# Sample attention with keys and values sent for separately and squares in a scratch, and weight units taken chunk by chunk behind a norm

## The edit

1. `unit` takes two forms. With `norm` the chunks run outside and the two tiles inside. Without, it first takes all products with `wH`, as soon as `hi_done` says that this is there, and then all with `wL` behind `lo_done`.
2. `sequence` takes `kv`, 0 for keys and 1 for values, and sends them apart, each into its half of the same buffers: 18 DMAs for a sequence, the pages' with 128 KB, rows of 1 KB. SP's half of pair 1 goes out when the compression has come to `cmp_pe` 6, no longer behind the prompt's attention (`o_placed` 8). Keys of pairs 2 and 3 go out when the squares and transposes of the pair that had the buffer are done (`keys_read`), values after `s_pv` as before. `Vp`, `Wo`, `Oo` and `stat` lie elsewhere, where `spread` lies too, so that its load moves behind `o_placed` 8.
3. ACT writes the squares into two scratch buffers (`sqt`; `S` and `PTs` for pair 0), in six parts, straight from the landed keys; DVE sums each and raises `s_summed`. `roots` comes ahead of the last chunk's copies, `take_roots` at the end. The compressed branch is weighed for all four pairs ahead of the loop (`weigh_compressed`, `compressed_output` into `Oc4`), and `gather` takes 4 blocks in place of 6 and adds `Oc4`.
4. POOL's fill of `cP` and the diagonals wait for `h_ready` 16, the end of norm 1's `h`.

```diff
@@ -436,16 +440,27 @@
...
+        def squared(i, n):
+
+            if i > 0:
+                return sqt[n % 2][:, :, :]
+            return S[:, 0:1024].rearrange("p (n c) -> p n c", n=4) if n % 2 == 0 else PTs[:, 0:8, :].rearrange("p (n b) q -> p n (b q)", n=4)
...
+        def sequence(eng, b, kv):
...
             for j in range(8):
                 page = eng.value_load(ptab[0:1, 8 * b + j:8 * b + j + 1], min_val=0, max_val=cache.shape[0] - 1)
-                eng.dma_start(kvp[i][b2][:, j], cache[bass.ds(page, 1), :, 0].rearrange("i p v g d -> (i p) v (g d)")
-                              ).then_inc(kv_landed[i][j // 4] if b2 == 0 else kv_pooled[i], 16)
-            eng.dma_start(kvw[i][b2][:, :, :, :], a["state_win_kv"][0, b].rearrange("(n p) v g d -> p n v (g d)", p=P)
-                          ).then_inc(kv_landed[i][2] if b2 == 0 else kv_pooled[i], 16)
+                eng.dma_start(kvp[i][b2][:, j, kv, :], cache[bass.ds(page, 1), :, 0, kv].rearrange("i p g d -> (i p) (g d)")
+                              ).then_inc(kv_landed[i][b2][kv], 16)
+            eng.dma_start(kvw[i][b2][:, :, kv, :], a["state_win_kv"][0, b, :, kv].rearrange("(n p) g d -> p n (g d)", p=P)
+                          ).then_inc(kv_landed[i][b2][kv], 16)
+
+        def keys_read(eng, i):
+
+            eng.wait_ge(s_sq, 6 * i + 6)
+            eng.wait_ge(s_turned, turn_slot("keys", i, 11) + 1)
...
@@ -539,13 +554,16 @@
...
                 sp.wait_ge(laid, 6)
-                sequence(sp, 0)
-                sp.wait_ge(o_placed, 8)
-                sequence(sp, 2)
-                sp.wait_ge(s_pv, 1)
-                sequence(sp, 4)
-                sp.wait_ge(s_pv, 3)
-                sequence(sp, 6)
+                for kv in range(2):
+                    sequence(sp, 0, kv)
+                sp.wait_ge(cmp_pe, 6)
+                for kv in range(2):
+                    sequence(sp, 2, kv)
+                for i in range(2):
+                    keys_read(sp, i)
+                    sequence(sp, 4 + 2 * i, 0)
+                    sp.wait_ge(s_pv, 2 * i + 1)
+                    sequence(sp, 4 + 2 * i, 1)
...
@@ -992,27 +1012,37 @@
...
-                def square_keys(i, c):
-
-                    for b2 in range(2):
...
-                        k = (kvp[i % 2][b2][:, 4 * c:4 * c + 4] if c < 2 else kvw[i % 2][b2][:, 0:4])[:, :, 0, :]
-                        nc.scalar.activation(k, k, ACT.Square).then_inc(s_sq, 1)
+                def square_keys(i, n):
+
+                    c, b2 = divmod(n, 2)
+                    if n < 2:
+                        act.wait_ge(kv_landed[i % 2][b2][0], 144 * (i // 2 + 1))
+                    else:
+                        act.wait_ge(s_summed, 6 * i + n - 1)
+                    if i == 1 and n == 0:
+                        act.wait_ge(s_small, 3)
+                    k = (kvp[i % 2][b2][:, 4 * c:4 * c + 4] if c < 2 else kvw[i % 2][b2][:, 0:4])[:, :, 0, :]
+                    nc.scalar.activation(squared(i, n), k, ACT.Square).then_inc(s_sq, 1)
...
                 def roots(i):
 
                     act.wait_ge(s_var, 2 * i + 1)
                     nc.scalar.activation(kss3[:, 1, :], kss3[:, 0, :], ACT.Sqrt).then_inc(s_root, 1)
                     nc.scalar.preload_act_table(ACT.Exp)
-                    m = turn_slot("roots", i)
-                    act.wait_ge(s_turned, m + 1)
-                    nc.scalar.activation(rT[:, :], ps[0:96, 4 + m % 2, 0:P], ACT.Copy).then_inc(s_taken, 1)
...
@@ -1036,40 +1066,46 @@
...
                 for i in range(4):
                     if i < 3:
+                        square_keys(i + 1, 0)
+                        square_keys(i + 1, 1)
                         take_keys(i + 1, 0)
-                        exps_of(i, 0)
-                        square_keys(i + 1, 0)
-                        take_weights(i, 0)
+                    exps_of(i, 0)
+                    if i < 3:
+                        square_keys(i + 1, 2)
+                        square_keys(i + 1, 3)
+                    take_weights(i, 0)
+                    if i < 3:
                         take_keys(i + 1, 1)
-                        exps_of(i, 1)
-                        square_keys(i + 1, 1)
-                        for k in range(1, 4):
-                            take_weights(i, k)
+                    exps_of(i, 1)
+                    if i < 3:
+                        square_keys(i + 1, 4)
+                        square_keys(i + 1, 5)
+                    for k in range(1, 4):
+                        take_weights(i, k)
+                    if i < 3:
+                        roots(i + 1)
                         take_keys(i + 1, 2)
-                        square_keys(i + 1, 2)
                         keep_scores(i + 1)
-                        roots(i + 1)
-                    else:
-                        exps_of(i, 0)
-                        take_weights(i, 0)
-                        exps_of(i, 1)
-                        for k in range(1, 4):
-                            take_weights(i, k)
+                        take_roots(i + 1)
...
@@ -1588,19 +1626,27 @@
...
+                def sum_squares_of(i, n):
+
+                    c, b2 = divmod(n, 2)
+                    dve.wait_ge(s_sq, 6 * i + n + 1)
+                    nc.vector.tensor_reduce(kss3[:, 0, :].rearrange("p (n b g) -> p n b g", n=12, b=2)[:, 4 * c:4 * c + 4, b2, :],
+                                            squared(i, n).rearrange("p n (g d) -> p n g d", d=HD), AX.X, ALU.add).then_inc(s_summed, 1)
...
@@ -1628,12 +1674,16 @@
...
                     normalise(i, 2)
+                    if i < 3:
+                        sum_squares_of(i + 1, 0)
...
@@ -1642,6 +1692,8 @@
...
                     nc.vector.tensor_scalar(smallS[:, 4:5], smallS[:, 8:9], -1.0, None, ALU.mult).then_inc(s_max, 1)
+                    if i < 3:
+                        sum_squares_of(i + 1, 1)
...
@@ -1684,19 +1737,21 @@
...
-                variance(0, reduce_squares(0, 2))
+                variance(0)
                 invert_roots(0)
+                compressed_output()
                 for i in range(4):
                     softmax(i)
                     if i < 3:
-                        reduce_squares(i + 1, 0)
+                        sum_squares_of(i + 1, 2)
+                        sum_squares_of(i + 1, 3)
                     ready = factors(i)
                     if i < 3:
-                        reduce_squares(i + 1, 1)
-                        variance(i + 1, reduce_squares(i + 1, 2))
+                        sum_squares_of(i + 1, 4)
+                        sum_squares_of(i + 1, 5)
+                        variance(i + 1)
+                        invert_roots(i + 1)
                     gather(i, ready)
-                    if i < 3:
-                        invert_roots(i + 1)
...
@@ -1764,14 +1819,23 @@
...
-                pe.wait_ge(lo_done, n + 3)
-                for t in range(2):
+                if norm is not None:
+                    pe.wait_ge(lo_done, n + 3)
                     for k in range(k0, k1):
-                        if norm is not None and t == 0:
-
-                            pe.wait_ge(h_ready, KD * norm + k + 1)
-                        mm = product(banks + t, parity, (k - k0) * UW + t * P, H[:, k, :], L[:, k, :],
-                                     first and k == k0, last and k == k1 - 1)
+
+                        pe.wait_ge(h_ready, KD * norm + k + 1)
+                        for t in range(2):
+                            mm = product(banks + t, parity, (k - k0) * UW + t * P, H[:, k, :], L[:, k, :],
+                                         first and k == k0, last and k == k1 - 1)
+                else:
+                    blocks = [(t, k, (k - k0) * UW + t * P) for t in range(2) for k in range(k0, k1)]
+                    pe.wait_ge(hi_done, n + 1)
+                    for t, k, c in blocks:
+                        nc.tensor.matmul(ps[:, banks + t, 0:T], wH[parity][:, c:c + P], L[:, k, :], start=first and k == k0, stop=False)
+                        nc.tensor.matmul(ps[:, banks + t, 0:T], wH[parity][:, c:c + P], H[:, k, :], start=False, stop=False)
+                    pe.wait_ge(lo_done, n + 3)
+                    for t, k, c in blocks:
+                        mm = nc.tensor.matmul(ps[:, banks + t, 0:T], wL[parity][:, c:c + P], H[:, k, :], start=False, stop=last and k == k1 - 1)
...
@@ -2255,30 +2332,33 @@
...
+                weigh_compressed()
                 for i in range(4):
                     spread_roots(i, 0)
                     spread_roots(i, 1)
                     if i < 3:
-                        turn_keys(i + 1, 0)
+                        turn_keys(i + 1, 0, 0)
                     spread_roots(i, 2)
                     if i < 3:
+                        turn_keys(i + 1, 0, 1)
                         score_keys(i + 1, 0)
                     turn_weights(i, 0)
                     if i < 3:
-                        turn_keys(i + 1, 1)
```

(18 more changed lines are left out.)

156 lines of the change are left out of this document (93 added, 63 removed).

## What the kernel has to compute

```python
def modulate(x, g, shift, scale):
    return rmsnorm(x, g) * (1 + scale) + shift
def ffn_half(x, g, shift, scale, gate, w1, w2):
    a, b = jnp.split(modulate(x, g, shift, scale) @ w1, 2, axis=-1)
    return x + 0.5 * gate * ((jax.nn.silu(a) * b) @ w2)
def nsa_mix(h, past_cmp, past_sel, win_buf, q_start, w_in, w_out, qn_g, kn_g, pe, w1, w2, table):
    ...
    kc = rmsnorm(compress(cmp_full[:, :, 0], pe[0], w1[0], w2[0]), kn_g)
    vc = compress(cmp_full[:, :, 1], pe[1], w1[1], w2[1])
    o_cmp, p_cmp = cmp_attend(q, kc, vc, q_pos, table)
    idx, valid = select_blocks(p_cmp, q_pos, kc.shape[1], nsb)
    kb = to_blocks(rmsnorm(sel_full[:, :, 0], kn_g))
    vb = to_blocks(sel_full[:, :, 1])
    o_sel = selected_branch(q, kb, vb, idx, valid, q_pos, table)
    ...
        o_win = window_attend(q[:, None], rmsnorm(ctx[:, :, 0], kn_g)[:, None], ctx[:, :, 1][:, None],
                              q_pos[None], k_pos, table)[:, 0]
    o = gates[:, :, 0] * o_cmp + gates[:, :, 1] * o_sel + gates[:, :, 2] * o_win
```

## The kernel as it stood

| | us |
|---|---|
| median of 3 runs | 1815.81 |
| lowest, highest | 1815.66, 1824.41 |
| profiled execution | 1821.91 |
| its span | 1820.2 |

### Profiler output for the unedited kernel

The page is one execution under the profiler, slowest core; times in us unless marked ns, Lnnn a source line. Parts: engine busy times, 40 slices in busy tenths (PEclk is TensorE's granted clock), DMA queues, the critical chain, the costliest instruction groups (busy, mean ns, idle before and its releaser), DMA issues.

```text
span 1820.2 us, 31024 instructions
## 1 busy us (share of the span) xinstructions
PE 1613.7 (89%) x11896; PEld 1454.3 (80%) x11896; DVE 826.3 (45%) x1185; ACT 701.9 (39%) x866; POOL 168.0 (9%) x287
## 2 busy tenths in 40 slices
PE   4799999898799999799999798999986665799997
PEld 1499988796699998599999697888865444799997
DVE  0344443676454443354443432344266445554442
ACT  1333332341333333333333233565366455333332
POOL 6000000623020000000000001222211110000000
PEclk9699999899899999899999699999889887899999
DMA  9677677442266667766645453344443431345443
GB/s 259 212 233 226 221 240 247 127 147 69 88 206 228 207 217 246 231 198 218 209 158 163 141 162 83 81 114 130 184 152 140 139 139 47 116 141 165 163 146 104
DMA packets 261704, 304.74 MB, mean 167 GB/s; under 512 B 8793, under 2 KB 244417, under 8 KB 261496
## 3 DMA queue, kind: packets, MB, share of 16 engines
q1 hardware_dynamic: 253584, 274.96, 47.3%
q0 software_dynamic: 8048, 28.77, 4.6%
HBM read 300.51 MB, written 11.92 MB: 172 GB/s over the span
## 4 chain that ended last, share of the span: by engine, by line
PE 76%; DVE 9%; DMA 6%; ACT 5%; issue 2%; SPq 0%; POOLq 0%; POOL 0%; DVEq 0%; ACTq 0%
PE ps L1761 18%; PE ps L1763 17%; PE ps L1762 17%; PE ps L1986 7%; PE ps L1784 4%; DMA raw<-in_ffn_w_dram 3%; PE ps L1970 2%; DMA ada<-in_ada_w_dram 1%; DVE wL L1146 1%; ACT wH L739 1%; DMA kvw<-in_state_win_kv_dram 1%; PE ps L1799 1%; PE ps L2083 1%; PE ps L2157 1%; PE ps L1792 1%
## 5 line engine op out<-in xcount | busy, mean ns | idle before, releaser
L1761 PE MATMUL ps<-hH,wL 128*128 128x288 f32 x1824 | 558.2, 306 | 30.6 <-DVE hL L1203 12.2
L1146 DVE TENSOR_TENSOR wL<-raw,wH 128x2048 fp32r<-128x2048 f32 (+2 forms) x176 | 365.1, 2074 | 420.6 <-ACT wH L739 420.6
L739 ACT ACTIVATE wH<-raw 128x2048 fp32r<-128x2048 f32 (+2 forms) x176 | 306.2, 1740 | 640.7 <-PE ps L1763 528.1
L1762 PE MATMUL ps<-hL,wH 128*128 128x288 f32 x1824 | 545.8, 299 | 0.0
L1763 PE MATMUL ps<-hH,wH 128*128 128x288 f32 x1824 | 544.0, 298 | 0.0
L1761 PEld LDWEIGHTS ps<-hH,wL 128*128 128x128 f32 x1824 | 348.6, 191 | 53.3 <-issue 29.2
L1762 PEld LDWEIGHTS ps<-hL,wH 128*128 128x128 f32 x1824 | 350.6, 192 | 0.2
L1763 PEld LDWEIGHTS ps<-hH,wH 128*128 128x128 f32 x1824 | 350.7, 192 | 0.0
L1761 PE MATMUL ps<-hidH,wL 128*128 128x288 f32 x704 | 213.0, 303 | 9.0 <-DVE wL L1146 9.0
L1762 PE MATMUL ps<-hidL,wH 128*128 128x288 f32 x704 | 208.4, 296 | 0.0
L1763 PE MATMUL ps<-hidH,wH 128*128 128x288 f32 x704 | 208.0, 295 | 0.0
(11 more groups left out here) (366 smaller groups left out, 1683.5 us busy)
## 6 DMA issues: line engine op xcount, KB each, us to landing
raw<-in_ffn_w_dram SPq DMA_DIRECT2D x88, 1024.0 KB, 5.1
ada<-in_ada_w_dram SPq DMA_DIRECT2D x72, 1024.0 KB, 5.2
raw<-in_ffn_w_dram SPq DMA_DIRECT2D x32, 768.0 KB, 4.4
raw<-in_ffn_w_dram SPq DMA_DIRECT2D x32, 640.0 KB, 5.6
craw<-in_cache_cmp_kv_dram SPq DMA_DIRECT2D x64, 256.0 KB, 3.5
raw<-in_nsa_w_in_dram SPq DMA_DIRECT2D x10, 1024.0 KB, 5.3
raw<-in_even_w_in_dram SPq DMA_DIRECT2D x8, 1024.0 KB, 5.5
kvp<-in_cache_sel_kv_dram SPq DMA_DIRECT2D x32, 256.0 KB, 5.8
```

Of the source, the lines that this page charges most:

```text
L739: nc.scalar.activation(wH[parity][:, 0:k * UW], raw[parity][:, 0:k * UW], ACT.Copy).then_inc(hi_done, 1)
L1146: nc.vector.tensor_tensor(wL[parity][:, 0:k * UW], raw[parity][:, 0:k * UW], wH[parity][:, 0:k * UW].bitcast(F32), ALU.subtract).then_inc( ...
L1761: nc.tensor.matmul(o, l_, rhsH, start=first, stop=False)
L1762: nc.tensor.matmul(o, h, rhsL, start=False, stop=False)
```

## On the chip

Faster: a run takes 2.8% less time than it did.

| | us |
|---|---|
| before, median of three of the four runs beside it (lowest, highest) | 1815.81 (1815.66, 1824.41) |
| after, median of 4 runs (lowest, highest) | 1767.34 (1764.97, 1771.67) |
| ratio after to before (95% interval) | 0.972 (0.969 to 0.975) |
| profiled execution after, its span | 1766.63, 1764.9 |

The fourth run of before took 3919.13 us, in a slow state of the chip, and is left out. The ratio is that of the mean times. On the 1815.8 us of the prediction it makes 1765 us, 51 us less, with an interval of 45 to 56; forecast were 46 us and 1770. The profiled executions differ by 55.3 us (1821.91 and 1766.63). The forecast held, in its size too, but some of its terms were off, and one of its causes was wrong.

A forecast was written before the change was run, and what follows sets the result against it. TensorE, busy 89% of the span, was taken as the bound, with time in its idle and half-clock stretches. 7.9 + 7.0 + 18.9 + 11.6 + 0.6 = 46.0 us off the 1815.8 median gave 1770 us, range 1756 to 1790.

The forecast's parts named there:

- Units without norm: FFN second-matrix matmuls: taking `wH` products first removes TensorE's idle time behind `lower`, 7.9 us of 9.0.
- Norm units: First units behind norms: each chunk feeds 6 matmuls, so TensorE no longer starves; 7.0 us in sum, norm 1 giving 4.2.
- start late enough that 48 matmuls bound them already: First units of norms 2 and 5: 48 matmuls already set their length, so only 0.2 us gained each.
- POOL's release: Norm 1: diagonals moved behind `h_ready` take POOL out of DVE's way; the unit starts about 0.75 us sooner.
- The tail: Second part of a sample-attention iteration: 8.6 us in place of 13.64, so 5.0 us less in each of three.
- The head: First part of a sample-attention iteration, 19.32 us: window exponentials start sooner, 1.3 us less in each of three.
- the clock rises as well: Rival: attention heads at full clock save 2.9 us each, 11.6 in four, 57.6 in all, 1758 us; chance 0.14.
- The waits for keys: Sample attention: keys sent earlier and apart from values remove TensorE's two waits for key transfers, 11.6 us.
- my 3.6 us: Time left for pair 3's keys: about 28 us until they are turned, against issues of some 21 us and landing.
- late keys: Rival: 128 KB DMAs at half rate make 14 us of stall at pair 3, 1784 us; chance 0.10.
- The refilled round trips: Rival: ACT-TensorE hand-overs in the attention leave the tail 0.7 and head 0.3 us, 1786 us; chance 0.17.
- Dearer matmuls: Rival: new order in units without norm hides weight loads less well; 13.3 ns each makes 1838 us; chance 0.03.

The follow-up runs named there:

- x3: The kernel before with only the high-part-first form of units without norm: 1814.12 us, ratio 0.996.
- x4: The kernel after with POOL's fill and diagonals released as before, by `sq_done` 8: 1766.16 us, ratio 0.970 to before.
- x7: The kernel after with ACT's table loads and root behind the last `KT` copies, root's copy before the scores' copy: 1762.53 us, ratio 0.968 to before.
- x5: The kernel after with the keys of pairs 2 and 3 sent only behind `s_pv`, still apart from values: 1796.16 us, ratio 0.986 to before.
- x6: The kernel after with keys and values in one DMA again, sent behind `s_pv`: 1805.1 us, ratio 0.990 to before.
- the four corners: Three iterations, keys late or early: squares in place 111.4 us (before), 101.1 (x10); squares in scratch with new order 113.2 (x6), 75.5 (after).
- x1: The kernel before with the new `unit` alone, both forms, POOL's diagonals released as before: 1804.28 us, ratio 0.990.
- x2: The kernel after with the old `unit` and POOL's wait as before, so the attention's change alone: 1784.25 us, ratio 0.979 to before.
- x12: The kernel after run once more, unchanged, beside x13 on one chip: 1765.32 us, ratio 0.971 to before.
- x13: x7 run once more, beside x12 on one chip: 1762.17 us, ratio 0.968 to before.
- x10: The kernel before, squares in place, with keys and values sent apart and keys of pairs 2 and 3 sent early: 1804.7 us, ratio 0.992.
- x11: x7 with four moves of work on DVE and TensorE to shorten the attention's iteration: 1766.47 us, ratio 0.972 to before.
- x8: The kernel before with 24 unread transposes of the identity in TensorE's wait for `kss`, pairs 1 to 3: 1821.61 us, ratio 1.000.

## Looking back

### Why the prediction was right, and where it was not

- **Units without norm, 7.9 us: right.** The group's idle time went from 9.0 to 0.9, x3 alone gives 7.6 (its interval is 3 to 12). The eight gaps behind `lower` were all of it.
- **Norm units, 7.0 us: right in sum for the wrong reason in one part.** The five units and norm 1's start give 7.7. I had 1.3, 1.1 and twice 0.2 for norms 0, 3, 2 and 5; they are 0.8, 0.6, 0.3 and 1.7. Norm 5 is off most: its clock rose while the chunks still came, so that fewer than 48 matmuls ran at half clock (0.67 before, 0.81 after), which my step "start late enough that 48 matmuls bound them already" had left out. Norm 1's unit is 8.67 us long, 8.8 was said, and it starts 1.1 us sooner, 0.75 was said: 4.4 us in all for my 4.2, where my own figures (12.1 - 8.8 + 0.75) make 4.1. But that POOL's release brings this is refuted by x4.
- **The tail, 5.0 us each: right to 0.1 us**, 8.59 for 8.6. The place I gave to the roots' order in it was not needed; without it the tail is 7.59 (x7).
- **The head, 1.3 us each: the mis-sized term.** It is 16.4 us in the second iteration, not 18.0. 18.0 had a share of half clock in it, and there is none: the rows of the three iterations say 1.00. This is the rival "the clock rises as well", which I priced at 2.9 for each of four heads and gave 0.14: its premise came true. From x5 and x6 the clock is worth 1.3 to 2.4 us an iteration, and the 1.6 by which the head was missed lies in it.
- **The waits for keys, 11.6 us: right**, there is none in after. The slack was overrated. The window of pair 3's odd sequence is issued at 1438.91 and lands at 1443.80; ACT squares from 1444.92, since squares now come first, ahead of the transposes on which I had reckoned my 3.6 us. 1.1 us are left. The DMAs of 128 KB do cost something, for which I took 0: the values of pair 2 and the keys of pair 3, as many bytes as a pair has, take from 1419.23 to 1443.80, 24.6 us for 6.3 MB or 256 GB/s, against 19.6 us and 320 GB/s before. The issues pace them: the last of a queue's 18 is out at 1436.95 on SP and 1438.91 on POOL, one in 1.04 and 1.13 us, and lands within 4.9 us, where the last one in before took 10.2. The 5 us are covered, so the case of late keys did not come. The Trainium skill, DMA: Bandwidth & Descriptors, section Bandwidth, points the right way with its rule on small transfers, but its 138 GB/s for one of 64 KB is far below what many of 128 KB on two queues reach in these rows, and the over 40 us that it would make were 24.6.
- **The refilled round trips** did not come: ACT's `KT` copies waited 50.5 us for TensorE over the whole sample attention before, and wait 9.2 us after.
- **Dearer matmuls** did not come: 753 in 100 us, 752 in the corresponding 100 us of before.
- What I did not see is that the terms of the attention are not a sum: the table of the four corners. The total was right because all of the change was made. From the first scores of the sample attention to the end, the kernel is 39 us shorter, not 31.

### What to carry to other kernels

When two waits stand one behind the other, a wait for an engine and then one for a transfer, read what each is worth alone before adding them. Here removing the first, or raising the clock ahead of the second, only moved the time into the second (113.2 and 114.9 us for 111.4), while removing the second alone paid almost its length (10.3 of 11.6); once it was gone the first paid 25.6. So begin with the one that ends last. Products that need only the first half of an operand can be run ahead of the others at no cost in pitch, and where a producer comes chunk by chunk, give each chunk all the work that waits for it. After such a change look at what was moved ahead along with it: the roots' early place cost 1 us an iteration, which one exchange of lines gave back (x7).

### What the runs showed of the hardware

- POOL and DVE beside each other settled into a fixed turn in norm 1, one operation each (0.58 us a pair, DVE's operations 0.66 us) or two of DVE's to one of POOL's (0.83 us, DVE's 0.47 to 0.51), with the same operations in both. x1 and x4 showed the second; before, x2 and x3 the first.
- TensorE's granted clock stayed at 1.00 for the 75.5 us of the three iterations in after, x2 and x12, whose longest idle time of TensorE is 1.4 us, and for the 72.5 us in x7 and x13 (1.2 us). It went between its two levels in every iteration of before and x10, behind an idle time of 4.6 us or more, and in the two of x6 that waited 16.5 and 17.4 us for keys; its first, with 1.4 us at most, stayed at 1.00. In x11 it fell once behind 1.75 us, while the same idle time in the next iteration left it at 1.00.
- Transposes whose result nobody reads, put into a wait of 4.6 us, kept the clock up: the 24 matmuls behind it took 2.9 us (x8) in place of 5.46 and 4.73.
- 36 DMAs of 128 and 512 KB for a pair, the small ones landing 3.1 us (SP) and 3.4 us (POOL) after their issue in the median, came at 256 GB/s, their issues taking 19.7 of the 24.6 us; 18 of twice the size came at 320.
